# Summing the first eight chunks of an input projection with the input channels as outer loop, beside modulation tiles laid out by column

## The chip, the cores and the metric

The kernel runs as one program on all 8 cores of one Trainium2 chip. Every core computes the whole first block and the shared parts of the second; each core owns 32 of the 256 tokens of the output. The metric is the device time of the slowest core in microseconds, as the median of several runs; lower is better.

## The reference, cut to what matters

A transformer layer with a gated delta rule and sparse attention comes first, a second layer with retention, block attention and product-key experts follows. The change is in the first steps of the first layer:

```
mod = silu(c) @ ada_w + ada_b                      # 1024 -> 6 x 1024
shift1, scale1, gate1, shift2, scale2, gate2 = split(mod, 6)
h = rmsnorm(x, norm1_w) * (1 + scale1) + shift1    # 256 tokens x 1024
proj = h @ w_in                                    # 24 chunks of 128 columns, and 20 small columns
qkv = silu(causal_dwconv(concat(gq, gk, gv)))      # 12 chunks: 4 q, 4 k, 4 v
...                                                # delta rule (a triangular inverse in 7 levels), sparse attention
x = x + gate1 * (mix @ w_out)
x = x + gate2 * ffn(rmsnorm(x, norm2_w) * (1 + scale2) + shift2)
```

So a product of the first projection needs shift1 and scale1 of its input channels; gate1, shift2, scale2 and gate2 are needed later.

## The kernel before

**Transposed activations.** Tokens lie along the free dimension: `x`, `tmp`, `hhi`, `hlo` are [128 channels, 8, 256 tokens]. Products are made in three parts (`products`, L399): the weight and the input are each split in a high and a low part, and high*high, high*low and low*high are summed. ScalarE makes a weight tile's high part (`split_hi`, L385), VectorE its low part (`split_lo`, L393), both into one of three buffers.

**The stream.** All weights come as 512 KB tiles [128, 1024] in the order of the list `STREAM`, issued by SP alone (L480). Tile g goes into slot g % 8 of a ring as long as the first stages run, and SP waits, in order, until the tile that is 8 places earlier has been used. For a modulation tile that is `ada_used` (TensorE), for a split tile it is `lo_made` (VectorE):

```
used = {"ada": ada_used, "raw": raw_used, "split": lo_made}
```

**Modulation.** `ada_w` is 48 tiles: 6 rows of the result (shift1, scale1, gate1, ...) times 8 groups of input channels. `ada_product` (L557) makes four matmuls of 256 columns side by side in four column groups; after 8 tiles a row is complete, VectorE copies it (`row_kept`), and `mod_sum` turns it into columns. The first 16 tiles (rows 0 and 1) stand ahead of everything else, and all of shift1 and scale1 is known before the norm's output is made. Rows 2 and 3 lie between chunks of the projection, row 4 in four groups of two tiles between the levels of the inverse (`ada_late`), row 5 ahead of the second norm.

**The projection.** A "win" tile holds one chunk: 128 output columns with all 1024 input channels. `segment_T` (L411) runs 8 x 3 products into one half bank and hands the chunk to ScalarE, which copies it twice for the 12 chunks that have a convolution (`cv`, `proj`). VectorE makes three taps of each convolution (`conv`). Chunks 0 to 19 are one loop per engine. Between the chunks each engine has smaller steps at fixed places: on TensorE `small_products` (the 20 small columns) after chunk 3, `decay_sums` after 8, `head_sums` after 16, `values_turned` after 18, `key_products` after 19; on ScalarE the list `between`; on VectorE the list in `win(j)`.

**The late stage.** After chunk 19 the levels of a triangular inverse (`level_x`, `level_y`), the sparse attention, chunks 20 to 23 and the modulation row 4 alternate on TensorE in an order written out by hand. Each engine works through its own queue in order and waits for semaphores.

## Time and profile before

| | |
|---|---|
| runs shown | 699.12, 701.48, 704.06 us, median 701.48 |
| profiled execution | 704.68 us, span of the slowest core (core 1) 702.8 us |
| spans of the cores | 684.7 to 702.8 us |
| TensorE busy | 566.0 us, 81% of the span |
| VectorE, ScalarE, GpSimd busy | 376.7, 309.4, 82.8 us |
| DMA | 166.99 MB, mean 238 GB/s |

All rows below are of core 1 in this one execution. Times are microseconds from the start of its span. PE is TensorE, PEld its weight loads, DVE VectorE, ACT ScalarE, POOL GpSimd, SP the engine that issues the weight transfers. PEclk is the share of the full TensorE clock of 2.4 GHz that was granted; 0.50 is the lower level, 1.2 GHz.

### The profile page before, as it was taken

The numbers are of one execution on the slowest core, as the hardware profiler recorded it, in microseconds if no ns is written. First come the engines' busy times: TensorE is split into PE (matmuls) and PEld (weight loads), VectorE is DVE, ScalarE is ACT, GpSimd is POOL, SyncE is SP. The second block draws the span as 40 slices with busy tenths as digits, with TensorE's granted clock in tenths as the row PEclk, the third lists the DMA queues.
The fourth block names the chain that finished last, engine by engine and source line by source line (L and its number), as shares of the span: only waits on it lengthen the run. The fifth ranks groups of instructions, "written<-read, shape, count | busy, mean of one in ns | idle before, by whom it ended". The sixth has DMA issues, their size and how long they took to land.

```text
span 702.8 us, 12544 instructions; the slowest of 8 cores (684.7 to 702.8 us)
## 1 busy us (share of the span) xinstructions
PE 566.0 (81%) x5303; PEld 468.0 (67%) x5303; DVE 376.7 (54%) x639; ACT 309.4 (44%) x545; POOL 82.8 (12%) x91
## 2 busy tenths in 40 slices
PE   4659999989888999999999999979999773000465
PEld 3259888978775889999999899968867431000111
DVE  0065754557555558888888544484324008876100
ACT  3044556726156446666666533355222011766100
POOL 0010000000000000000000200010000003888730
PEclk9758999999899999999999999998878665555556
DMA  8997769257320699966656398529799993999994
GB/s 268 336 298 229 219 215 314 92 156 263 100 87 0 194 333 339 334 206 212 190 180 183 112 303 287 210 95 286 247 308 343 327 318 102 311 339 330 328 332 181
DMA packets 46281, 166.99 MB, mean 238 GB/s; under 512 B 5432, under 2 KB 5744, under 8 KB 46096
## 3 DMA queue, kind: packets, MB, share of 16 engines
q1 hardware_dynamic: 36000, 130.57, 56.8%
q0 software_dynamic: 10224, 35.60, 15.4%
q8 instruction: 42, 0.69, 0.4%
q14 instruction: 15, 0.12, 0.1%
HBM read 166.01 MB, written 0.14 MB: 236 GB/s over the span
## 4 chain that ended last, share of the span: by engine, by line
PE 65%; POOL 10%; DMA 8%; DVE 7%; ACT 5%; issue 4%; SPq 1%; DVEq 0%; POOLq 0%; ACTq 0%
PE ps L402 15%; PE ps L403 14%; PE ps L404 14%; PE ps L935 6%; POOL more L527 4%; DMA wrows<-in_v,idx 3%; PE ps L1003 3%; POOL raw L527 2%; DMA spare<-in_w_ada 2%; POOL wrows L527 2%; PE ps L562 2%; DMA raw<-in_w_win 2%; POOL vrows L527 1%; DVE tmp L1523 1%; PE ps L535 1%
## 5 line engine op out<-in xcount | busy, mean ns | idle before, releaser
L402 PE MATMUL ps<-hhi,whi 128*128 128x256 f32 x672 | 200.9, 299 | 9.4 <-DVE hlo L1521 6.2
L403 PE MATMUL ps<-hlo,whi 128*128 128x256 f32 x672 | 194.2, 289 | 0.0
L404 PE MATMUL ps<-hhi,wlo 128*128 128x256 f32 x672 | 194.0, 289 | 0.0
L402 PEld LDWEIGHTS ps<-hhi,whi 128*128 128x128 f32 x672 | 133.2, 198 | 18.2 <-issue 10.3
L403 PEld LDWEIGHTS ps<-hlo,whi 128*128 128x128 f32 x672 | 133.6, 199 | 0.7 <-issue 0.5
L404 PEld LDWEIGHTS ps<-hhi,wlo 128*128 128x128 f32 x672 | 133.5, 199 | 0.0
L397 DVE TENSOR_TENSOR wlo<-raw,whi 128x1024 fp32r<-128x1024 f32 x50 | 61.0, 1223 | 57.9 <-ACT whi L391 57.8
L397 DVE TENSOR_TENSOR wlo<-more,whi 128x1024 fp32r<-128x1024 f32 x45 | 54.9, 1223 | 31.6 <-ACT whi L391 31.6
L391 ACT ACTIVATE whi<-raw 128x1024 fp32r<-128x1024 f32 x50 | 52.7, 1056 | 36.5 <-DMA raw<-in_w_win 20.9
L1110 PE MATMUL ps<-wrows,wsel 128*32 128x256 f32 x64 | 6.8, 552 | 70.4 <-DVE wsel L2036 68.1
L391 ACT ACTIVATE whi<-more 128x1024 fp32r<-128x1024 f32 x45 | 47.4, 1053 | 25.3 <-PE ps L404 25.3
L1110 PEld LDWEIGHTS ps<-wrows,wsel 128*32 128x32 f32 x64 | 1.9, 137 | 74.8 <-DVE wsel L2036 68.9
L402 PE MATMUL ps<-ahi,whi 128*128 128x256 f32 x176 | 49.6, 282 | 1.4 <-DVE alo L1850 1.4
L404 PE MATMUL ps<-ahi,wlo 128*128 128x256 f32 x176 | 49.5, 281 | 0.0
L403 PE MATMUL ps<-alo,whi 128*128 128x256 f32 x176 | 49.5, 281 | 0.0
L1391 ACT ACTIVATE uc<-ps,upc 128x256 f32<-128x256 f32 x44 | 24.9, 565 | 45.2 <-PE ps L404 45.1
L1490 ACT ACTIVATE prod<-prod 128x1024 f32<-128x1024 f32 x32 | 33.8, 1057 | 16.6 <-DVE prod L2032 15.9
L402 PEld LDWEIGHTS ps<-ahi,whi 128*128 128x128 f32 x176 | 33.1, 188 | 1.9 <-DVE alo L1850 1.9
L403 PEld LDWEIGHTS ps<-alo,whi 128*128 128x128 f32 x176 | 33.1, 188 | 0.0
L404 PEld LDWEIGHTS ps<-ahi,wlo 128*128 128x128 f32 x176 | 33.1, 188 | 0.0
L1838 DVE SCALAR_TENSOR_TENSOR uc<-ps,upc,uc 128x255 f32<-128x255 f32 x44 | 21.1, 480 | 14.4 <-ACT uc L1391 14.3
L562 PE MATMUL ps<-raw,csl 128*32 128x256 f32 x288 | 23.3, 428 | 6.0 <-DMA raw<-in_w_ada 6.0
(465 smaller groups left out, 918.3 us busy)
## 6 DMA issues: line engine op xcount, KB each, us to landing
raw<-in_w_ada SPq DMA_DIRECT2D x36, 512.0 KB, 9.0
more<-in_w_up SPq DMA_DIRECT2D x28, 512.0 KB, 10.8
raw<-in_w_win SPq DMA_DIRECT2D x20, 512.0 KB, 8.1
raw<-in_w_up SPq DMA_DIRECT2D x14, 512.0 KB, 16.7
more<-in_w_down SPq DMA_DIRECT2D x12, 512.0 KB, 4.3
more<-in_w_ada SPq DMA_DIRECT2D x8, 512.0 KB, 10.8
late<-in_w_pq SPq DMA_DIRECT2D x8, 512.0 KB, 17.8
raw<-in_w_cmp SPq DMA_DIRECT2D x7, 512.0 KB, 4.6
```

Of the source, the lines that this page charges most:

```text
L391: act.activation(whi[:, half(g), :], tile(g), ACT.Copy).then_inc(hi_made, 1)
L397: dve.tensor_tensor(wlo[:, half(g), :], tile(g), whi[:, half(g), :].bitcast(f32), sub).then_inc(lo_made, 1)
L402: pe.matmul(o, wh, bh, start=start, stop=False, skip_group_check=True)
L403: pe.matmul(o, wh, bl, start=False, stop=False, skip_group_check=True)
L404: return pe.matmul(o, wl, bh, start=False, stop=stop, skip_group_check=True)
L527: pool.indirect_dma_start(row(n), None, A["u" if n < GATHERS else "v"], bass.IndirectOffsetOnAxis(idx[:, c:c + 1], 0)).then_inc(rows_loade ...
L562: last = pe.matmul(o[group(j), :], csl[:, r % KC:r % KC + 1].to_broadcast([P, OWN]), tile(g)[:, j * QW:(j + 1) * QW], start=r % KC == 0, s ...
L935: last = pe.matmul(ps[group(j), bank_, 0:QW], lhs(k % per_set), tile(g)[:, j * QW:(j + 1) * QW], start=k % per_set == 0, stop=k % per_set ...
L1003: last = pe.matmul(o, htok[:, u, c * P:(c + 1) * P], weights(u), start=u == 0, stop=u == TT - 1)
L1391: act.activation(uc[:, j % 4, :], chunk_bank(g), ACT.Identity, bias=w[:, 3:4], scale=w[:, 2:3]).then_inc(S("up_scaled"), 1)
L1490: act.activation(prod[:, c % 2, :], prod[:, c % 2, :], ACT.Copy, accum_out=dots[:, c:c + 1]).then_inc(S("dot_made"), 1)
L1838: dve.scalar_tensor_tensor(o[:, 1:SEQ], b[:, 0:SEQ - 1], w[:, 1:2], o[:, 1:SEQ], mul, add).then_inc(S("up_tap"), 1)
```

## The change

What it does:

- The 8 "win" tiles of the chunks 0 to 7 (q and k of the delta rule) become 8 "wk" tiles, each with one group of 128 input channels and all 1024 columns of these chunks. The products of tile c need only channel group c of the normed input. They go into four whole banks (0 to 3), which four matmuls with zeros open before, and all eight chunks are complete after the last tile.
- Rows 0 and 1 of the modulation are laid out anew: tile 2c holds shift1 of channel group c, tile 2c+1 scale1 of group c, each for all 1024 inputs. `ada_columns` makes 8 matmuls of 128 columns per tile, VectorE copies, `columns_summed` makes two columns of them, and `chunk_factors` and `chunk_normed` make gain, shift and the normed input of group c.
- The stream begins with two modulation tiles and one weight tile, eight times over.
- ScalarE copies the four banks afterwards (`front_kept`), two chunks at a time; VectorE makes two convolutions per chunk in chunks 8 to 13. The small steps move to later chunks: `small_products` after chunk 8, `decay_sums` after 13.
- Row 2 of the modulation lies after chunks 9 to 12, two tiles each. Rows 3 and 4 both lie in the late stage, in four groups of four tiles, in bank 4, and are copied and turned together. "win" tiles are counted from chunk 8 on, so chunk 21 is "win" tile 13.

The diff, cut; the lines left out rename counters, move the small steps of ScalarE and VectorE as told, and adapt `mod_kept` and `mod_sum` to counts that are passed in:

```diff
-STREAM = [("ada1", 16), ("win", 4)] + [("ada2", 1), ("win", 1)] * 8
-STREAM += [("ada2", 2), ("win", 1), ("ada2", 2), ("win", 1), ("ada2", 2), ("win", 1), ("ada2", 2), ("win", 5), ("tok", 2), ("win", 1), ("cmp", 8)]
-STREAM += [("ada2", 2), ("win", 1), ("ada2", 2), ("win", 1), ("ada2", 2), ("win", 1), ("ada2", 2), ("wout", 8), ("up", 2), ...
+FRONT = KC
+STREAM = [("ada1", 2), ("wk", 1)] * KC + [("win", 4)] + [("ada2", 2), ("win", 1)] * 4 + [("win", 4), ("tok", 2), ("win", 1), ("cmp", 8)]
+STREAM += [("ada2", 4), ("win", 1)] * 3 + [("ada2", 4), ("wout", 8), ("up", 2), ...
 # TensorE
+            def ada_columns(c):
+                for i in range(2):
+                    g = T["ada1"][2 * c + i]
+                    wait_loaded(pe, g)
+                    for k in range(KC):
+                        last = pe.matmul(ps[group(k % GROUPS), 5 + c % 2, i * P:(i + 1) * P], csl[:, k:k + 1].to_broadcast([P, OWN]), tile(g)[:, k * P:(k + 1) * P],
+                                         start=k < GROUPS, stop=k >= GROUPS, skip_group_check=True)
+                    last.then_inc(ada_used, 1)
+            def columns_summed(c):
+                pe.wait_ge(S("ada_kept"), c + 1)
+                for i in range(2):
+                    last = pe.matmul(ps[:, 7, 2 * c + i:2 * c + i + 1], modr[:, c % 2, i * P:(i + 1) * P], block_of[:, 0:1], start=True, stop=True)
+                last.then_inc(S("mod_summed"), 1)
+            def front_products(c, part):
+                g = T["wk"][c]
+                if part == 0:
+                    pe.wait_ge(S("h_lo"), c + 1)
+                    pe.wait_ge(lo_made, nth(g))
+                for i in range(part * FRONT // 2, (part + 1) * FRONT // 2):
+                    last = products(pe, g, ps[:, i // 2, (i % 2) * SEQ:(i % 2 + 1) * SEQ], slice(i * P, (i + 1) * P), hhi[:, c, :], hlo[:, c, :], False, False)
+                    if c == KC - 1 and i % 2 and i < FRONT - 1:
+                        last.then_inc(S("front_bank"), 1)
+                if part:
+                    last.then_inc(tile_used, 1)
+            pe.wait_ge(S("zeros0_made"), 1)
+            for b in range(FRONT // 2):
+                pe.matmul(ps[:, b, :], hlo[:, 6, 0:P], hlo[:, 6:8, :].rearrange("p a b -> p (a b)"), start=True, stop=False, skip_group_check=True)
             pe.wait_ge(S("c_silu"), 1)
-            for n in range(2):
-                for k in range(KC):
-                    ada_product(KC * n + k, ps[:, 1 + n, 0:QW])
-                mod_sum(n, ps[:, 3, KC * n:KC * (n + 1)], modr[:, n, :])
-            win_products = segment_T(pe, "win", hhi, hlo, "win_kept", norm=0)
+            ada_columns(0)
+            ada_columns(1)
+            columns_summed(0)
+            columns_summed(1)
+            for c in range(KC - 3):
+                front_products(c, 0)
+                ada_columns(c + 2)
+                front_products(c, 1)
+                columns_summed(c + 2)
+            front_products(KC - 3, 0)
+            front_products(KC - 3, 1)
+            ada_columns(KC - 1)
+            front_products(KC - 2, 0)
+            columns_summed(KC - 1)
+            front_products(KC - 2, 1)
+            front_products(KC - 1, 0)
+            front_products(KC - 1, 1)
+            win_products = segment_T(pe, "win", hhi, hlo, "win_kept", count0=FRONT, norm=0)
             def win(j):
-                win_products(j)
-                if 1 <= j <= 8:
-                    ada_early(2 * KC + j - 1, 1)
-                if 10 <= j <= 13:
-                    ada_early(3 * KC + 2 * (j - 10), 2)
-                if j == 3:
+                win_products(j - FRONT)
+                if j == 8:
                     small_products()
-                if j == 8:
+                if 9 <= j <= 12:
+                    for r in range(2 * (j - 9), 2 * (j - 8)):
+                        ada_product(2 * KC + r, ps[:, 5, 0:QW])
+                if j == 13:
                     decay_sums()
...
-            ada_late(4 * KC, 2)
+            ada_late(3 * KC, 4)
             level_x(2)
...
-            ada_late(4 * KC + 2, 2)
+            ada_late(3 * KC + 4, 4)
             level_x(3)
             compressed()
-            ada_late(4 * KC + 4, 2)
+            ada_late(4 * KC, 4)
             level_y(3)
...
-            ada_late(4 * KC + 6, 2)
+            ada_late(4 * KC + 4, 4)
 # ScalarE
             norm_squares(0)
+            act.wait_ge(S("zf0_made"), 1)
+            act.activation(hlo[:, 6:8, :], rs[:, 2:4, :], ACT.Copy).then_inc(S("zeros0_made"), 1)
+            split_hi(act, T["wk"][0])
             act.wait_ge(S("eps_made"), 1)
             norm_root(0)
-            for g in range(LEAD):
-                split_hi(act, T["win"][g])
-            norm_out(0)
+            def front_kept(b):
+                if b < FRONT // 2 - 1:
+                    act.wait_ge(S("front_bank"), b + 1)
+                else:
+                    act.wait_ge(tile_used, nth(T["wk"][-1]))
+                for i in range(2):
+                    j = 2 * b + i
+                    act.activation(cv[:, j, :], ps[:, b, i * SEQ:(i + 1) * SEQ], ACT.Identity, scale=prm[:, 32 + 4 * j + 3:32 + 4 * j + 4])
+                act.activation(proj[:, 2 * b:2 * b + 2, :].rearrange("p a b -> p (a b)"), bank(b), ACT.Copy).then_inc(S("win_kept"), 2)
+            for c in range(KC):
+                norm_hi(0, c)
+                split_hi(act, SPLITS[c + 1])
+            split_hi(act, SPLITS[KC + 1])
+            h_made(0)
+            h_made(4)
+            front_kept(0)
-            between = {1: [lambda: h_made(0)], 2: [lambda: h_made(4)], 4: [small_kept], 6: [gates], 9: [sums_kept], 11: [decays],
-                       12: [silu_qk], 13: [silu_v], 16: [head_roots], 18: [sparse_squares, values_kept], 19: [keys_kept]}
+            between = {8: [lambda: front_kept(1), lambda: front_kept(2)], 9: [lambda: front_kept(3), small_kept], 11: [gates], 12: [silu_qk], 14: [sums_kept, silu_v],
+                       16: [decays, head_roots], 18: [sparse_squares, values_kept], 19: [keys_kept]}
 # VectorE
+            def columns_kept(c):
+                dve.wait_ge(ada_used, 2 * c + 2)
+                dve.tensor_copy(modr[:, c % 2, :], ps[:, 5 + c % 2, 0:QW]).then_inc(S("ada_kept"), 1)
+            def chunk_factors(c):
+                dve.wait_ge(S("mod_summed"), c + 1)
+                dve.tensor_tensor(shifts[:, 0, c:c + 1], ps[:, 7, 2 * c:2 * c + 1], prm[:, 104 + c:105 + c], add)
+                link(dve.scalar_tensor_tensor(gains[:, 0, c:c + 1], ps[:, 7, 2 * c + 1:2 * c + 2], gains[:, 1, c:c + 1], prm[:, c:c + 1], add, mul))
+            def chunk_normed(c):
+                dve.scalar_tensor_tensor(tmp[:, c, :], x[:, c, :], gains[:, 0, c:c + 1], rs[:, 0, :], mul, mul).then_inc(S("norm_scaled"), 1)
+                split_lo(dve, T["wk"][c])
+                dve.wait_ge(S("h_hi"), c + 1)
+                dve.scalar_tensor_tensor(hlo[:, c, :], tmp[:, c, :], shifts[:, 0, c:c + 1], hhi[:, c, :].bitcast(f32), add, sub).then_inc(S("h_lo"), 1)
+            columns_kept(0)
+            chunk_factors(0)
+            columns_kept(1)
+            dve.wait_ge(S("norm_root"), 1)
+            chunk_normed(0)
+            for c in range(1, KC):
+                chunk_factors(c)
+                chunk_normed(c)
+                if c < KC - 1:
+                    columns_kept(c + 1)
             for g in range(LEAD):
                 split_lo(dve, T["win"][g])
...
-                split_lo(dve, ahead(T["win"][j]))
-                if 1 <= j <= CONV:
-                    conv(j - 1)
+                split_lo(dve, ahead(T["win"][j - FRONT]))
+                if j <= 13:
+                    conv(2 * (j - FRONT))
+                    conv(2 * (j - FRONT) + 1)
...
-            row_kept(4, modr[:, 0, :], ps[:, 4, 0:QW])
+            row_kept(4, flat(modr[:, :, :]), ps[:, 4, :])
 # host layout
+    ada1 = g["ada_w"][:, :2 * D].reshape(KC, P, 2, KC, P).transpose(3, 2, 1, 0, 4).reshape(2 * KC, P, TILE)
-        "ada1": ada[:RAW1], "ada2": ada[RAW1:], "win": _chunks(np.concatenate([gq, gk, gv, nq, ks, kw, kc, vc, gz], 1)),
+        "ada1": ada1, "ada2": ada[RAW1:], "wk": np.concatenate([gq, gk], 1), "win": _chunks(np.concatenate([gv, nq, ks, kw, kc, vc, gz], 1)),
```

## Rows read from the trace of the kernel before

**Rows 1.** The page, part 4: shares of the chain that ended last, by engine.

```profile
PE 65%; POOL 10%; DMA 8%; DVE 7%; ACT 5%; issue 4%; SPq 1%; DVEq 0%; POOLq 0%; ACTq 0%
```

**Rows 2.** Windows of the front: us, busy us of each engine, PEclk, DMA share, GB/s.

```profile
20.00:44.20 24.20, 11.46 (x96) 4.02 (x88) 5.57 (x14) 3.38 (x5) 3.42 (x6) 0.62 1.00 333
...
44.20:49.30 5.10, 5.07 (x20) 4.77 (x21) 4.76 (x13) 3.53 (x7) 0.00 (x0) 0.50 1.01 344
```

**Rows 3.** Order of time, TensorE in the front: start us, us, instructions, idle before.

```profile
16.44 2.36 PE L562 MATMUL ps<-raw,csl 128*32 128x256 f32 x40
...
34.70 1.08 PE L562 MATMUL ps<-spare,csl 128*32 128x256 f32 x8 [0.27 <-DMA spare<-in_w_ada]
...
44.23 0.55 PE L402 MATMUL ps<-hhi,whi 128*128 128x256 f32 x1 [2.50 <-DVE hlo L1521]
```

**Rows 4.** Order of time, TensorE from the first projection chunks to the late stage.

```profile
56.48 0.64 PE L562 MATMUL ps<-raw,csl 128*32 128x256 f32 x8
...
60.12 0.64 PE L562 MATMUL ps<-raw,csl 128*32 128x256 f32 x8
...
60.69 4.78 PE L587 MATMUL ps<-wsm,tmp 128*128 128x20 f32 x32
...
70.41 0.64 PE L562 MATMUL ps<-raw,csl 128*32 128x256 f32 x8
...
81.31 0.64 PE L562 MATMUL ps<-raw,csl 128*32 128x256 f32 x8
...
132.58 0.49 PE L626 MATMUL ps<-kbT,proj 128*128 128x128 f32 x2 [0.58 <-DVE kbT L1616]
...
200.15 0.61 PE L570 MATMUL ps<-cst,modr 128*128 128x4 f32 x4 [0.50 <-DVE modr L1536]
```

**Rows 5.** Order of time of four engines in the late stage; a transfer's us to landing.

```profile
151.93 1.94 PE L697 MATMUL ps<-raw,blk 128*16 128x128 f32 x64
...
155.64 0.64 PE L562 MATMUL ps<-raw,csl 128*32 128x256 f32 x8 [1.14 <-DMA raw<-in_w_ada]
...
170.06 1.15 PE L722 MATMUL ps<-Xs,TTh 64*64 64x64 f32 x32
...
163.54 1.06 ACT L391 ACTIVATE whi<-raw 128x1024 fp32r<-128x1024 f32 x1 [1.43 <-DMA raw<-in_w_win]
...
169.01 1.22 DVE L397 TENSOR_TENSOR wlo<-raw,whi 128x1024 fp32r<-128x1024 f32 x1
...
156.34 14.25 SPq L482 DMA_DIRECT2D raw<-in_w_ada  x2
...
raw<-in_w_cmp SPq DMA_DIRECT2D x1, 512.0 KB, 4.6
```

**Rows 6.** Order of time, VectorE in the first projection.

```profile
52.97 1.51 DVE L1566 SCALAR_TENSOR_TENSOR cv<-proj,prm,cv 128x255 f32<-128x255 f32 x3
...
98.18 1.66 DVE L1594 TENSOR_SCALAR DT<-gcB,gsm 128x128 f32<-128x128 f32 x8
...
128.72 1.22 DVE L1613 TENSOR_TENSOR proj<-proj,rs 128x1024 f32<-128x1024 f32 x1
...
132.44 2.35 DVE L397 TENSOR_TENSOR wlo<-raw,whi 128x1024 fp32r<-128x1024 f32 x2
```

**Rows 7.** Order of time, ScalarE in the first projection.

```profile
100.28 1.06 ACT L1200 ACTIVATE DT<-DT 128x1024 f32<-128x1024 f32 x1
...
102.58 1.05 ACT L391 ACTIVATE whi<-raw 128x1024 fp32r<-128x1024 f32 x1
...
108.42 1.05 ACT L1212 ACTIVATE proj<-cv 128x1024 f32<-128x1024 f32 x1
...
112.58 1.06 ACT L391 ACTIVATE whi<-raw 128x1024 fp32r<-128x1024 f32 x1
...
122.54 1.11 ACT L1219 ACTIVATE rs<-ps,epsc 128x1024 f32<-128x1024 f32 x1 [3.69 <-PE ps L608]
...
126.51 1.04 ACT L391 ACTIVATE whi<-raw 128x1024 fp32r<-128x1024 f32 x1
```

More of the change, by code:

```diff
@@ L660, in win @@
                     key_products()
-            tiles("win", win, 0, FIRST_FILL)
+            for j in range(FRONT, FIRST_FILL):
+                win(j)
             def tok(j):
@@ L849, in _ @@
             scores_second(1)
-            mod_sum(4, ps[:, 4, QW:QW + KC], modr[:, 0, :])
+            for n in range(2):
+                mod_sum(KC + 2, ps[:, 4, KC * n:KC * (n + 1)], modr[:, n, :])
             level_x(6)
@@ L1255, in win @@
                     step_()
-            tiles("win", win, 0, FIRST_FILL)
+            for j in range(FRONT, FIRST_FILL):
+                win(j)
             def tok_split(j):
@@ L1660, in win @@
                     products_decayed()
-            tiles("win", win, 0, FIRST_FILL)
+            for j in range(FRONT, FIRST_FILL):
+                win(j)
             def blocks():
```

83 lines of the change are left out of this document (35 added, 48 removed).

## The prediction

> **What bounds the kernel now.** The page comes first: the chain that ended last is TensorE for two thirds [rows 1]. So whatever moves its work to an earlier time is worth something, if nothing else takes its place. Then the windows of the front: from 20 to 44.2 us TensorE is busy for 11.46 of 24.20 us at 0.62 of its clock, while the DMA is at its full share [rows 2]. The order of time shows why: the sixteen modulation tiles are awaited one after another, the last is used at 34.70, and the first product starts at 44.23, released by VectorE's low half of the normed input [rows 3]. From there to the end of the first stage TensorE is busy all the time [rows 4]. Later it alternates with the levels of the triangular inverse. Two resources are thus idle where the other works: TensorE in the front, and the DMA in the later stages, where only the ring of eight slots holds it back [rows 5]. The change buys the first with the second.
>
> **The front.** Terms on TensorE. A chunk of 24 products with one modulation tile repeats every 60.12 - 56.48 = 3.64 us, of which the tile is 0.64: a chunk costs 3.0 us at full clock [rows 4]. A column tile is eight matmuls of 128 columns in four column groups, the form of the compression tile, which takes 1.94 / 4 = 0.49 us [rows 5]; a pair is 1.0. A column sum is like a modulation sum, 0.61 with its fill [rows 4]; I take 0.5. Nothing moves ahead of 16.44, where the modulation products start now [rows 3]. Opening four banks with zeros is four matmuls of 512 columns, at most twice the 256 of a product each, about 1 us; two pairs, 2.0; then a sum, VectorE's factors (0.5, an estimate for two linked small operations), a copy, the scaled chunk, its low weights (1.22 [rows 5]) and its low half, where each pass over 256 columns is put at 0.4 to 0.5 like a convolution tap, 1.51 / 3 [rows 6]. The first product starts near 23.4 instead of 44.2.
>
> From there the order is: half a chunk, a pair, half a chunk, a sum. Eight chunks 24.0, six pairs 6.0, six sums 3.0. The clock has fallen by then: now it stands at 0.50 (the 1.2 GHz level) for the 5.1 us after the first product and then rises [rows 2]; the same once costs 2.1 us. Before the last chunk TensorE has nothing but half a chunk while VectorE makes factors, scaled chunk, low weights and low half (about 2.7): 1.4 of waiting. Sum 36.5, so the eight chunks end at 59.9, against 81.31 now [rows 4]: 21.4 us ahead.
>
> What could hold this: the DMA. A tile takes 1.5 to 1.6 us at 333 GB/s [rows 2], three to a chunk are 4.7, and a chunk with its pair and its sum needs 4.5 of TensorE. The last modulation tile lands near 45.6 where now it is 34.7 [rows 3], but TensorE's late start leaves it about 4 us behind the DMA throughout, which pays for the waits. A weight tile's slot is freed by VectorE's low split some 5 us after landing, and the ring is 8 tiles or 12 us deep; even. VectorE has 3.1 us per chunk, ScalarE 1.6: both hidden. POOL's six transfers of constants wait for all sixteen modulation tiles and so start near 51 instead of 36. Six small transfers stand against the 11 us until the small products ask at 62.5; I cost them at nothing, and up to 2 us if they land behind the ring's tiles.
>
> **The middle, up to the key products.** Now this takes 132.58 - 81.31 = 51.3 us [rows 4]. Added in it are the small products, which now lie ahead: 4.78 us of 20-column matmuls, after which a chunk takes until 70.41, so 5.0 instead of 3.0, as at the low clock [rows 4]: 6.8. Gone from it are two modulation tiles and a sum, 1.5, and the 1.0 of waits of now. Its work is 55.6 us. But ScalarE and VectorE have more in less time: each convolution is 1.51 [rows 6], and two per chunk plus a split are 4.2 against 3.0 to 4.1 on TensorE. Three places wait. Chunk 10 waits for the copies of all four front banks, the last of which ScalarE can only make after chunk 9: 1.2. The decay sums wait for VectorE: 0.8. The long one starts at the end of chunk 14. ScalarE copies the sums (1.0, a pass over 1024 columns like a split), makes the values' SiLU, squares and loads a table (112.58 - 108.42 = 4.2) and splits (1.0); VectorE splits (1.2) and makes the differences (1.7); ScalarE makes decays (102.58 - 100.28 = 2.3), roots (126.51 - 122.54 = 4.0) and a split (1.0); VectorE splits (1.2), decays (1.2) and scales the heads (132.44 - 128.72 = 3.7) [rows 6, 7]. With the small steps between them that is 22.5 to 23. TensorE has 20.1 of work beside it (five chunks, the head sums, the turned values): 2.9 of waiting. Sum 4.9. The middle is 60.5 instead of 51.3, and the key products start 21.4 - 9.2 = 12.2 us earlier. Bounds: 5 us less where ScalarE's queue is worse than I see, 4 more where these waits are covered.
>
> **The late stage.** Eight modulation tiles are moved here, and each group is four instead of two, ahead of each projection tile in SP's queue. All in the time of before:
> - First group. Two tiles were waited for until 155.64 [rows 5]. From there to the landing of the projection tile that ScalarE waits for at 163.54 are four tiles, so 2.0 us each; with 1.9, the fourth lands at 159.4: 3.7 later, the two extra products (0.53 each) within it.
> - Second group: loaded, two more tiles, 1.1.
> - Third group. Its third tile now falls into the slot of projection chunk 21, counted through the ring. Already now SP stands 14.25 us at such a tile until VectorE has split that chunk at 169.01 [rows 5], but that tile belongs to the last group and costs nothing. Now TensorE needs it right after the compressed values. VectorE splits only after level 3's first half, which the first two groups delay by 4.8; it was 0.6 behind then and waits now, so it splits from 173.2 to 174.4. One tile on an idle queue takes 4.6 us from issue [rows 5]: 179.1, its neighbour 1.0 more, the product 0.5. Level 3's second half starts at 180.6 instead of 170.06 [rows 5], so all three groups cost 10.5. Behind the waiting transfer in SP's queue stand chunk 23 and the fourth group, needed 10 us later; behind the waiting matmul, the whole inverse.
> - ScalarE's split of chunk 22 stands ahead of the exponential of the compression, and that tile is four tiles later: near 170. It releases at 171.4, just before TensorE asks: nothing more.
> - Fourth group 1.1 to 1.5, the wider copy 0.3.
>
> Together 12.1, between 9 (all transfers 1.5 us per tile, 3.6 alone) and 14. I let none of it come back, since the levels behind it follow from one another.
>
> The page "DMA: Bandwidth & Descriptors" of the Trainium skill (section "Anatomy of one DMA — SWDGE (gpsimd) path") puts a DMA of GpSimd at 2.0 us plus its bytes over 436 GB/s, which for such a tile is an estimate of 3.2 us; by that the third group would end 1.4 us sooner. The trace's own landing time is 4.6 [rows 5], and the sum uses that.
>
> **The sum.** -12.2 + 12.1 = 0. The profiled execution took 704.7 us; it stays there. It is 3.2 above the median of the runs shown; the forecast as a median is 701.5. Behind this stage everything is shifted as one: nothing there is changed but a counter.
>
> **Rivals.**
> - *Slower: the clock never gets up in the front.* TensorE waits a little at every chunk and mixes in column sums of one column. For it: 0.62 of the clock in 20 to 44.2 with short waits for each tile [rows 2]; the fall after the small products. Against: one modulation tile per chunk does not bring it down [rows 4], and at the low clock a chunk with its pair and sum takes some 7 us against 4.7 of DMA, so TensorE would be busy without pause, as after 44.23, when it rose. Each chunk at the low clock costs 2.1; it decides once four or more are, and all eight would be 15 more than forecast: 716. Chance 0.18. The Trainium skill, "TensorE: Matmul & The Clock Gate" (section "HAM oscillation — how this bites in real kernels"), says that a loop which waits for DMA at each tile along the sum starts each tile cold. By that rule it is the 716; the rows above show both behaviours.
> - *Slower: the ring starves in the front*, since a slot waits for VectorE instead of for TensorE alone: 1 us per chunk, 709. Chance 0.06.
> - *Faster: the other engines don't hold the middle*, and the third group's tiles land sooner: 4 and 3.5 us back, 693 to 695. For it: TensorE has hardly a wait on them now [rows 4]. Chance 0.22.
> - *It doesn't do what it says*: the eight chunks end near 81 again because each waits for its own shift and gain. That is the first rival at its worst; VectorE's 3.1 us a chunk speak against it.
>
> **Chances.** The forecast 0.54 (697 to 707), the others as above. A change of 1% is about what a measurement of this kernel can tell. Faster by over 1%: 0.23, within 1%: 0.54, slower by over 1%: 0.23. The range takes in the faster rival and the first half of the clock's: 692 to 711.
>
> **What the profile after would show.** First product at 23 to 24; clock up by 29; eighth chunk done at 60; small products behind it; key products near 120; a wait of about 5 us for a modulation tile in the third late group, SP held by VectorE's split; level 3's second half 2 us earlier than before at most. It is wrong if the late group has no such wait, if the clock in 25 to 60 is under 0.9, or if the key products stand at 124 or later.

## The result, and the profile after

The changed kernel took 701.97 us (median of 20 runs, 698.96 to 749.98) against 699.73 us (20 runs, 693.75 to 747.77) of the kernel before on the same chips: a ratio of 1.0054, with a 95% interval of 1.0034 to 1.0074. The forecast was 701.5. A second comparison, told below, gave 1.0083 (1.0047 to 1.0120). The change costs 0.5% by the one and 0.8% by the other, and both intervals lie above 1.

The profiled execution of the changed kernel took 708.01 us, with core 5 the slowest (span 706.1); the rows here are of core 5 where nothing else is said. Because two dies seldom run alike, "core median" below is the median span of all cores on dies whose four cores all show a mean granted clock above 0.86; disturbed dies are left out of it, but not of the milestones of a profile, which are medians over its eight cores.

The page's part 4, the chain that ended last, by engine; TensorE's share is about what it was [rows 1]:

```profile
PE 67%; ACT 9%; issue 8%; DMA 7%; DVE 6%; DVEq 1%; SPq 0%; POOL 0%; ACTq 0%
```

The same windows as [rows 2] (the columns are as there):

```profile
20.00:44.20 24.20, 22.05 (x250) 20.19 (x251) 13.60 (x32) 7.51 (x10) 0.00 (x0) 0.86 0.98 299
44.20:49.30 5.10, 5.10 (x68) 4.77 (x67) 3.28 (x9) 1.57 (x2) 0.00 (x0) 1.00 1.01 329
```

TensorE was busy for 11.46 of these 24.2 us before and is for 22.05 now, and its mean clock went from 0.62 to 0.86. The order of time shows it beginning, where [rows 3] had the modulation tiles one by one:

```profile
17.84 1.95 PE L580 MATMUL ps<-raw,csl 128*32 128x128 f32 x64
...
21.16 0.61 PE L587 MATMUL ps<-cst,modr 128*128 128x1 f32 x4 [0.83 <-DVE modr L1616]
23.09 0.58 PE L403 MATMUL ps<-hhi,whi 128*128 128x256 f32 x1 [1.32 <-DVE hlo L1627]
...
56.88 0.38 PE L403 MATMUL ps<-hhi,whi 128*128 128x256 f32 x1 [0.89 <-DVE hlo L1627]
```

The first product starts at 23.09 instead of 44.23, and the last of the eight chunks at 56.88, so they end near 59.9 instead of 81.31 [rows 4]. Between these two rows TensorE waits once, for the 0.89 us of the last row. The middle, by the same view:

```profile
64.95 5.33 PE L632 MATMUL ps<-wsm,tmp 128*128 128x20 f32 x32 [2.07 <-DMA sel<-in_c_sel]
74.71 1.07 PE L563 MATMUL ps<-raw,csl 128*32 128x256 f32 x16
76.93 0.36 PE L403 MATMUL ps<-hhi,whi 128*128 128x256 f32 x1 [1.15 <-ACT proj L1230]
...
123.77 0.49 PE L671 MATMUL ps<-kbT,proj 128*128 128x128 f32 x2 [1.79 <-DVE kbT L1699]
```

The first of these lines holds a wait that [rows 4] has not: the constants from POOL land late. The key products start at 123.77, where the slowest core of before had them at 132.58. The late stage, TensorE first, then SP's queue and VectorE, is where [rows 5] answer:

```profile
150.00 0.64 PE L563 MATMUL ps<-raw,csl 128*32 128x256 f32 x8 [1.31 <-DMA raw<-in_w_ada]
153.33 1.08 PE L563 MATMUL ps<-raw,csl 128*32 128x256 f32 x8 [2.69 <-DMA raw<-in_w_ada]
154.34 1.98 PE L748 MATMUL ps<-Tm,BT 64*64 64x64 f32 x32
...
173.47 1.08 PE L563 MATMUL ps<-raw,csl 128*32 128x256 f32 x8 [4.05 <-DMA raw<-in_w_ada]
174.76 1.08 PE L563 MATMUL ps<-raw,csl 128*32 128x256 f32 x8 [0.21 <-DMA raw<-in_w_ada]
175.77 1.97 PE L759 MATMUL ps<-Xs,TTh 64*64 64x64 f32 x32
...
150.70 19.86 SPq L483 DMA_DIRECT2D raw<-in_w_ada  x4
...
168.51 1.22 DVE L398 TENSOR_TENSOR wlo<-raw,whi 128x1024 fp32r<-128x1024 f32 x1
```

Read it from below. VectorE splits chunk 21 from 168.51; only then does SP, which had been held for 19.86 us, issue the third tile of the third group; it lands at 173.47. TensorE waits 4.05 us for it. On the eight cores this wait is 5.64, 3.93, 5.36, 4.56, 3.74, 4.05, 5.33 and 4.11 us. And the products behind both waits have become longer: 32 products of one inversion level take 1.97 to 1.98 us, where they took 1.15 [rows 5]. The windows of core 2 give the clock for it (us, TensorE's busy us, PEclk, DMA share, GB/s):

```profile
160.00:172.00 12.00, 5.63 (x87) 0.71 0.56 134
172.00:185.00 13.00, 11.40 (x140) 0.76 0.32 107
```

### The profile page after: what moved, and what is told of

It is laid out like the page before. It is cut to its first block, busy times and chain, and to the rows that moved or that the text cites. A ratio compares the mean times of both kernels' runs of the same rounds, so it can differ in the third digit from the quotient of the medians.

```text
span 706.1 us, 12872 instructions; the slowest of 8 cores (692.5 to 706.1 us)
## 1 busy us (share of the span) xinstructions
PE 549.3 (78%) x5459; PEld 474.1 (67%) x5459; DVE 381.4 (54%) x659; ACT 309.7 (44%) x542; POOL 80.5 (11%) x91
## 4 chain that ended last, share of the span: by engine, by line
PE 67%; ACT 9%; issue 8%; DMA 7%; DVE 6%; DVEq 1%; SPq 0%; POOL 0%; ACTq 0%
PE ps L403 14%; PE ps L405 14%; PE ps L404 14%; ACT prod L1550 5%; PE ps L973 4%; DMA raw<-in_w_pq 3%; PE ps L1148 2%; PE ps L1041 2%; DMA raw<-in_w_ada 2%; PE ps L536 2%; PE ps L563 1%; DMA sel<-in_c_sel 1%; PE ps L580 1%; DMA x<-in_xT 1%; PE ps L748 1%
## 5 line engine op out<-in xcount | busy, mean ns | idle before, releaser
L398 DVE TENSOR_TENSOR wlo<-raw,whi 128x1024 fp32r<-128x1024 f32 x52 | 63.2, 1221 | 37.8 <-ACT whi L392 37.7
L392 ACT ACTIVATE whi<-raw 128x1024 fp32r<-128x1024 f32 x52 | 54.7, 1055 | 29.8 <-PE ps L405 17.1
L2111 DVE TENSOR_TENSOR prod<-more,hrep 128x1024 f32<-128x1024 f32 x12 | 14.7, 1225 | 20.1 <-ACT prod L1550 19.0
## 6 DMA issues: line engine op xcount, KB each, us to landing
more<-in_w_up SPq DMA_DIRECT2D x28, 512.0 KB, 10.7
```

What stands on the lines that cost most here:

```text
L392: act.activation(whi[:, half(g), :], tile(g), ACT.Copy).then_inc(hi_made, 1)
L398: dve.tensor_tensor(wlo[:, half(g), :], tile(g), whi[:, half(g), :].bitcast(f32), sub).then_inc(lo_made, 1)
L2111: dve.tensor_tensor(prod[:, c % 2, :], row(c), hrep[:, :, :].rearrange("p a b -> p (a b)"), mul).then_inc(S("u_multiplied"), 1)
```

## The experiments

The table has the start of the key products, the stretch from there to the products with the finished inverse ("late"), in us, by the medians of eight cores in one profiled execution ("late" is the difference of two such medians); the core median less that of before on the same chip; and the ratio of times to before with its 95% interval. "—" stands where too few runs could be compared.

| kernel | key products | late | core median | ratio |
|---|---|---|---|---|
| before | 131.4 | 74.2 | 0 | 1 |
| changed | 122.8 | 89.9 | | 1.0054 (1.0034 to 1.0074) |
| changed, second time | 121.0 | 87.8 | +4.0 | 1.0083 (1.0047 to 1.0120) |
| row 3 in the middle | 131.9 | 74.0 | -0.6 | — |
| late groups alone | 132.2 | 86.1 | +12.2 | 1.0178 (1.0103 to 1.0253) |
| third group parted | 120.8 | 82.3 | -3.0 | — |
| two waits filled | 121.4 | 88.3 | +1.4 | 1.0056 (0.9997 to 1.0114) |
| constants earlier | 118.1 | 91.7 | +0.1 | 1.0016 (0.9989 to 1.0043) |
| both groups parted, constants earlier | 117.9 | 81.0 | -6.0 | 0.9902 (0.9876 to 0.9928) |
| row 3 in the middle, earlier | 127.0 | 73.9 | -5.7 | 0.9928 (0.9908 to 0.9947) |
| three waits filled | 119.7 | 88.6 | +1.4 | 1.0020 (0.9989 to 1.0052) |
| sums first | 115.1 | 80.9 | -10.7 | 0.9868 (0.9829 to 0.9906) |
| sums and silu | 116.3 | 82.2 | -8.4 | 0.9874 (0.9841 to 0.9907) |
| before's front, groups parted | 131.3 | 81.2 | +5.2 | — |

**Row 3 back in the middle.** The new front with the old late stage:

```
-                if 9 <= j <= 12:
-                    for r in range(2 * (j - 9), 2 * (j - 8)):
-                        ada_product(2 * KC + r, ps[:, 5, 0:QW])
+                if 9 <= j <= 14:
+                    first = (0, 3, 6, 8, 11, 14, 16)
+                    for r in range(first[j - 9], first[j - 8]):
+                        ada_product(2 * KC + r, ps[:, 5, QW * (r // KC):QW * (r // KC + 1)])
...
-            ada_late(3 * KC, 4)
+            ada_late(4 * KC, 2)
```

(the other late groups, the stream, the copies and the sums accordingly; VectorE adds the modulation at chunk 16, as before.)

> The new front kept, row 3 of the modulation put back into the middle (tiles 3, 3, 2, 3, 3, 2 behind chunks 9 to 14), late groups of two tiles as before. In the changed kernel, medians of the eight cores: key products 8.6 us earlier than before, last V product 10.3 us later, so 18.9 us lost behind the key products. Theory A (the late groups of four cost those us, by the wait for the third group's tiles and by the lower TensorE clock behind each wait): the eight tiles add 8.8 us to the middle, of which up to 4.9 us lie in waits that TensorE has there anyway, so key products at 127 to 131.5; behind them everything runs as before, third-group wait under 1.5 us and granted clock 0.95 or more in 145 to 172; time 0 to 5 us under before, ratio 0.993 to 1.000. Rival B (what is lost behind the key products comes from the front's new order itself, for instance the split tiles' halves or the stream): key products as above, late stage still some 10 us longer, ratio 1.008 or more. Rival C (the middle covers nothing, and loses more by VectorE): key products at 132 to 136, ratio 1.001 to 1.007.

The late stage is back at 74.0 us: rival B falls, the loss behind the key products belongs to the groups of four. But the key products stand at 131.9, as in before: the front's 21 us are wholly given back in the middle. TensorE's waits of core 2 from 58 to 134 us (total us, times, longest) say to whom in part:

```profile
PE ps L653 <- DVE mod L1602: 4.4, 1, 4.4
PE ps L632 <- DMA sel<-in_c_sel: 2.0, 1, 2.0
PE ps L671 <- DVE kbT L1700: 1.8, 1, 1.8
```

The 4.4 us are of this experiment's own making: VectorE's addition stands too late. The 131.9 us lie between A's range (up to 131.5) and C's (from 132); the core median, 0.6 us under before, goes with A.

**The late groups alone.** The front of before, row 3 in late groups of four:

```
-                if 10 <= j <= 13:
-                    ada_early(3 * KC + 2 * (j - 10), 2)
...
-            ada_late(4 * KC, 2)
+            ada_late(3 * KC, 4)
```

> The kernel before with one part of the change: row 3 leaves the middle for late groups of four tiles, front as before. Theory A: key products some 8 to 9 us earlier than before where TensorE was the bound in the middle (122.5 to 125 in the median core), behind them the same loss as in the changed kernel (15 to 19 us, third-group wait of 4 us or more, clock under 0.9 in 145 to 185), so 6 to 11 us slower than before: ratio 1.009 to 1.016. Rival B (the late loss belongs to the front): late loss at most the 5.5 us of eight extra products less what they leave in the middle, ratio 0.995 to 1.002.

Late, +11.9 us; core median +12.2; ratio 1.0178, just above A's range; rival B falls here too. But half of theory A missed: the key products did not come earlier at all. TensorE's waits of core 2 in the same stretch, ScalarE there, and the same ScalarE window of core 2 before (us, busy us, PEclk, DMA share, GB/s):

```profile
PE ps L402 <- DVE wlo L397: 3.6, 3, 1.9
...
100.00:110.00 10.00, 9.95 (x11) 1.00 0.52 156
...
100.00:110.00 10.00, 9.91 (x15) 1.00 0.98 305
```

With the old front ScalarE is busy for 9.95 of these 10 us without row 3 and for 9.91 with it, and eight tiles of 0.64 us of TensorE lie beside its chain. Without them TensorE waits 3.6 us for VectorE's low halves, which wait in their turn for ScalarE's high halves, and runs from 110 to 120 at 0.83 of its clock. So row 3 cost next to nothing where it was, and costs 12 us where it went. The third group has the same wait as in the changed kernel, here of core 2:

```profile
175.92 1.08 PE L562 MATMUL ps<-raw,csl 128*32 128x256 f32 x8 [4.06 <-DMA raw<-in_w_ada]
177.18 1.08 PE L562 MATMUL ps<-raw,csl 128*32 128x256 f32 x8 [0.18 <-DMA raw<-in_w_ada]
```

With the control below this makes a two by two table of core medians, each against before on its own chip: both old 0, only the late stage new +12.2, only the front new -0.6, both new +4.0. Beside the new late stage the new front is worth 12.2 - 4.0 = 8.2 us.

**The third group parted.**

```
             compressed()
-            ada_late(4 * KC, 4)
+            ada_late(4 * KC, 2)
             level_y(3)
             win(21)
+            ada_late(4 * KC + 2, 2)
             level_x(4)
```

> The changed kernel with the third late group parted: two tiles where it stands, the other two behind chunk 21, stream unchanged. Theory A (wait and clock both cost): the wait of 4 to 5.6 us for the third tile goes, and with it the 1.2 GHz stretch behind it (32 products at 1.97 instead of 1.15 us, twice, and chunk 21), so 5 to 8 us faster than the changed kernel: ratio to before 0.994 to 0.999. Rival D (the wait is latent elsewhere: the tiles' arrival bounds the stage, and the wait reappears behind chunk 21 or at chunk 22): 0 to 2 us faster, ratio 1.003 to 1.007.

TensorE's order of time on core 4:

```profile
163.28 1.15 PE L759 MATMUL ps<-Xs,TTh 64*64 64x64 f32 x32
...
168.36 1.07 PE L563 MATMUL ps<-raw,csl 128*32 128x256 f32 x16
169.36 1.15 PE L748 MATMUL ps<-Tm,BT 64*64 64x64 f32 x32
```

No wait stands here at either pair, and the inversion's 32 products are at 1.15 us. So it is on cores 0, 2 and 7; on cores 1, 3, 5 and 6 waits of 1.1 to 1.8 us in all are left at the second pair, where the changed kernel had 3.9 to 6.6 at the same two tiles. The level behind it runs at 1.15 us on all eight. The late stage has 82.3 us instead of 87.8 to 89.9. The two executions that can be compared took 688.98 and 691.61 us, against 692.5 to 699.5 of seven of before, and the core median is 7 us below that of the changed kernel (-3.0 against +4.0). That is theory A; what came back of the wait behind chunk 21, as D has it, is the small part. The transfer could not be brought forward, since its slot depends on chunk 21's split, but its user could be put behind that chunk.

**Two waits filled.** The clock by itself:

```
+                    for _ in range({3 * KC + 1: 8, 3 * KC + 3: 16, 4 * KC + 2: 28}.get(r, 0)):
+                        pe.matmul(ps[:, 3, 0:SEQ], hhi[:, 0, 0:P], hhi[:, 0, :], start=True, stop=True)
                     ada_product(r, ...)
```

> The changed kernel with products of zero effect (128x256 each, into a bank nobody reads then) put in front of the tiles for which TensorE waits: 8 and 16 in the first late group, 28 in the third. They fill some 3 us of a wait of 4 to 5.6 us, and some 2.6 us of waits of 2.7 to 4 us. Nothing arrives earlier by it. Theory A with the clock as a term of its own: the products behind the waits run at 2.4 GHz (1.15 instead of 1.97 us for 32 products of an inversion level), 3 to 4 us faster than the changed kernel, ratio to before 0.999 to 1.002. Rival E (the clock's fall costs nothing since something else ends last, or a fill like this doesn't hold the clock): ratio 1.004 to 1.008, as the changed kernel or some tenths slower.

The cores of one execution make two groups. Core 4 first, then core 5:

```profile
162.26 3.61 PE L778 MATMUL ps<-hhi 128*128 128x256 f32 x28
166.25 0.64 PE L563 MATMUL ps<-raw,csl 128*32 128x256 f32 x8 [0.38 <-DMA raw<-in_w_ada]
167.55 0.64 PE L563 MATMUL ps<-raw,csl 128*32 128x256 f32 x8 [0.66 <-DMA raw<-in_w_ada]
168.12 1.15 PE L759 MATMUL ps<-Xs,TTh 64*64 64x64 f32 x32
174.28 0.40 PE L795 MATMUL ps<-sqc,cst 128*128 128x16 f32 x2
```

```profile
164.10 3.61 PE L778 MATMUL ps<-hhi 128*128 128x256 f32 x28
169.54 0.64 PE L563 MATMUL ps<-raw,csl 128*32 128x256 f32 x8 [1.83 <-DMA raw<-in_w_ada]
171.64 0.64 PE L563 MATMUL ps<-raw,csl 128*32 128x256 f32 x8 [1.46 <-DMA raw<-in_w_ada]
172.20 1.93 PE L759 MATMUL ps<-Xs,TTh 64*64 64x64 f32 x32
```

On core 4 the fill takes most of the wait, the level runs at 1.15 us, and from the fourth tile to the compression's sum it is 174.28 - 167.55 = 6.73 us; cores 0, 3 and 7 have 6.73, 6.73 and 6.72. On core 5, with 1.83 and 1.46 us left to wait, the clock fell: 1.93 us for the same 32 products and 8.27 to the sum; cores 1, 2 and 6, with 1.6 to 2.3 us left at the third tile, have 7.65 to 9.43. In the changed kernel, where nothing fills it, all eight cores have 8.36 to 9.32 there, 8.87 in the median, and 7.70 to 8.70, 8.35 in the median, in its second profile below. So the clock behind the third group costs 1.6 to 2.1 us by itself (8.35 or 8.87 less 6.73). The time does not decide it: 1.0056 lies in rival E's range, and its interval holds 1, the range of theory A and the changed kernel's 1.0054. The core median, +1.4 against +4.0, goes A's way.

**The changed kernel again,** unaltered, as a control:

> The changed kernel once more, unaltered, for its core spans beside those of the kernel before on the same chip. Where the changed kernel's loss behind the key products (some 10 us in the median core at the last V product) is real, the median core is 5 to 8 us above the median core of before, while the slowest core, which sets the time, is only 2 to 6 us above: ratio 1.003 to 1.008. If the difference of the medians came from the two profiled executions alone, medians lie within 3 us of each other.

The median of its runs is 701.22 against 695.55, the core median 692.7 against 688.7. The loss is real, in the cores as in the time; the 4.0 us are less than the 5 expected at least, and less than the 10 that the first two profiles had suggested.

**The constants earlier.** `pool.wait_ge(ada_used, RAW1)` became `pool.wait_ge(ada_used, 12)`.

> The changed kernel with one number altered: the small constants are issued when 12 modulation tiles have been used instead of 16. Theory F (the 2.1 to 2.7 us for which the small products wait are on the path that sets the end): the wait goes, decay sums and key products 2 us earlier, 1.5 to 2.5 us faster than the changed kernel. Rival G (the constants' bytes take the place of the front's own tiles, or the middle waits for ScalarE instead): the eighth chunk ends up to 1.5 us later, or the wait for the head sums grows, and the time stays within 1 us of the changed kernel.

Core 5 in order of time:

```profile
62.49 3.64 PE L632 MATMUL ps<-wsm,tmp 128*128 128x20 f32 x32
69.02 1.07 PE L563 MATMUL ps<-raw,csl 128*32 128x256 f32 x16
```

No wait, 3.64 us instead of 5.33, and the next tiles 6.5 us after the start instead of 9.8: on this core the wait had cost its 2.1 us and 3.2 more behind it. The granted clock from 65 to 75 us is 1.00 here and 0.66 in the changed kernel. That is the best case. Only core 7 shares the 1.00; the six others have 0.62 to 0.86 in this stretch, with no wait ahead of the small products either. Core 4 (us, TensorE's busy us, PEclk, DMA share, GB/s):

```profile
65.00:75.00 10.00, 8.86 (x69) 0.83 0.51 157
```

So the clock falls behind the 20-column products on most cores even without a wait, and the wait makes it worse. The key products come 2.9 us earlier than in the control. In this profile the late stage gives that back (91.7 against 87.8), but the core median is 3.9 us lower than the control's, and the interval lies below the control's (it overlaps with that of the first comparison, 1.0034 to 1.0074). Faster, as F has it; by how much is not settled by this run.

**Both groups parted, constants earlier.** As above, and

```
-            ada_late(3 * KC, 4)
+            ada_late(3 * KC, 2)
             level_x(2)
             pe.wait_ge(S("vtok_made"), TT)
             win(20)
+            ada_late(3 * KC + 2, 2)
```

> The changed kernel with both late groups that wait parted (the first: two tiles where it stands, two behind chunk 20; the third: two and two behind chunk 21) and the constants issued earlier. Parting the third group alone took the last V product from 694.5 to 681.6 us in the median core. Theory A: the first group's waits of 2.7 to 4 us and the 1.2 GHz stretch behind them (32 products at 1.97 instead of 1.15 us, some products of chunk 20) go too: 2 to 5 us under the kernel with the third group parted, 2 us more by the constants; ratio to before 0.982 to 0.990. Rival H (the first group's tiles are bound by the transfers, which run at a share of 0.93 to 0.99 in 145 to 160): the wait moves behind chunk 20 and only the constants give something, ratio 0.988 to 0.993.

0.9902 lies in H's range and just outside A's. The first group's waits did go: from the key products to the first scores it is 30.6 us by the medians, where it was 36.8 with the third group alone. But 4.0 of these 6.2 us are lost again before the compression's sum (19.4 us instead of 15.4). A new wait of some 2 us for VectorE, shown below, is one part of that; the rest stays open. The late stage takes 81.0 us, 1.3 less than with the third group alone; the constants give the other 2.9 at the key products. This kernel is 1.8% faster than the changed one (0.9902 / 1.0083) and has the same instructions, but for one number that GpSimd waits for, in another order.

**Row 3 in the middle, earlier.** Tiles 3, 3, 3, 3, 4 behind chunks 9 to 13, VectorE's copy at chunk 14, its addition ahead of the differences, and the constants earlier.

> Row 3 in the middle as in the first experiment, but its tiles end behind chunk 13 (3, 3, 3, 3, 4), its copy stands at chunk 14 and the modulation's addition ahead of the differences on VectorE, where TensorE waited 4.4 us for it; constants issued earlier. Theory I (in the first experiment the front's gain was lost in the middle to exactly these waits, 4.4 and 2.3 us): key products at 124 to 127 instead of 131.9 in the median core, late stage as before, ratio to before 0.989 to 0.995. Rival C (sixteen modulation tiles in the middle bring ScalarE's or VectorE's chain to the fore wherever they stand): key products at 129 to 132, ratio 0.996 to 1.003.

Theory I: key products at 127.0, late stage 73.9, ratio 0.9928. So the front's gain is to be had with either place for row 3; parted late groups are no worse than the middle.

**Three waits filled.** Sixteen idle products ahead of the small products, and 8, 18 and 33 in the late groups; constants late as in the changed kernel.

> The changed kernel with all its tiles and constants where they are, and products of zero effect in three of TensorE's waits: 16 ahead of the small products (a wait of 2.1 to 2.7 us), 8 and 18 ahead of the third and fourth tile of the first late group (0.7 to 2.9 us each), 33 ahead of the third tile of the third group (3.7 to 5.6 us). Nothing arrives earlier. Theory K (a wait costs its length and, behind it, products at 1.2 GHz until the clock is back): small products 3.6 instead of 5.3 to 6.2 us and chunk 9 in 3 instead of some 6 us, so decay sums 2 to 4 us earlier (87 to 89 in the median core); behind the third group 32 products in 1.15 instead of 1.97 us; together 3 to 6 us faster than the changed kernel, ratio to before 0.998 to 1.002. Rival E (the clock falls whatever fills the wait, or what it gives is waited for elsewhere): decay sums at 90 or later, ratio 1.004 to 1.009.

Core 0 in order of time:

```profile
60.47 2.08 PE L629 MATMUL ps<-hhi 128*128 128x256 f32 x16
62.39 3.64 PE L634 MATMUL ps<-wsm,tmp 128*128 128x20 f32 x32
70.41 1.07 PE L563 MATMUL ps<-raw,csl 128*32 128x256 f32 x16
```

The small products start at 63.2 in the median core, when the constants are there, as in the changed kernel (63.9 and 62.9), and yet the decay sums are at 88.6 instead of 91.7 and 90.7. From the start of the one to the start of the other it is 25.4 to 25.5 us here on seven of the eight cores, and 27.8 and 27.1 in the median core of the two profiles of the changed kernel: 1.6 to 2.3 us of clock. That part of theory K is shown. The time, 1.0020 against 1.0054 and 1.0083, and the core median, +1.4 against +4.0, point the same way, but the intervals overlap a little, and two of the eight cores in the profile (4 and 7) still had 32 products of a level at 1.97 and 1.89 us.

**Sums first.** The kernel with both groups parted left two waits of which VectorE was the cause. TensorE's waits on core 4 from 58 to 205 us, and below them VectorE ahead of the copy for which it waits:

```profile
PE ps L787 <- DVE hid L1793: 2.0, 1, 2.0
PE ps L653 <- DVE gsm L1675: 1.8, 1, 1.8
...
100.99 1.23 DVE L398 TENSOR_TENSOR wlo<-raw,whi 128x1024 fp32r<-128x1024 f32 x1 [7.26 <-ACT whi L392]
102.13 0.16 DVE L1603 TENSOR_TENSOR mod<-ps,prm 128x8 f32<-128x8 f32 x1
102.21 0.16 DVE L1675 COPY gsm<-ps 128x8 f32<-128x8 f32 x1
```

VectorE stood 7.26 us before a split, with a copy of 0.16 us behind it that needed none of that.

```
             def win(j):
+                if j == 15:
+                    mod_kept(2, KC + 1, ps[:, 5, 0:KC])
+                    differences()
+                    identities()
                 split_lo(dve, ahead(T["win"][j - FRONT]))
...
-            compressed()
             ada_late(4 * KC, 2)
+            compressed()
```

> The kernel with both late groups parted and the constants earlier, and VectorE's modulation addition, copy of the sums, differences and identities ahead of the split of chunk 17, for which it waited 7.3 us on ScalarE while TensorE waited 1.8 us for that copy; the third group's first two tiles ahead of the compressed products, where TensorE waited 2.0 us for VectorE. Theory L (these waits are on the path that sets the end): head sums without wait, key products 1.8 to 3.5 us earlier (114.5 to 116 in the median core), 1 us more behind the third group; 2 to 4 us faster, ratio to before 0.984 to 0.988. Rival M (ScalarE's chain of exponentials sets the key products, and the first late group's tiles come when they come): ratio 0.989 to 0.992.

Theory L: head sums without a wait (`99.44`, in the lines below), key products 2.8 us earlier, ratio 0.9868 with 0.9829 to 0.9906, the best kernel of this study. Its interval overlaps with that of the kernel that it came from (0.9876 to 0.9928). The gain is the first half of the edit: the wait before the compressed products is gone too, but the late stage takes 80.9 us as against 81.0.

```profile
93.78 0.17 DVE L1603 TENSOR_TENSOR mod<-ps,prm 128x8 f32<-128x8 f32 x1 [1.16 <-PE ps L571]
93.86 0.15 DVE L1675 COPY gsm<-ps 128x8 f32<-128x8 f32 x1
...
99.44 3.60 PE L653 MATMUL ps<-sq,cst 128*128 128x512 f32 x8
```

**Sums and silu.** `14: [sums_kept, silu_v]` became `14: [sums_kept], 15: [silu_v]`.

> As the kernel before in this list, and ScalarE's silu of the values with its squares and table load moved from chunk 14 to chunk 15, so that chunk 17's upper half is made ahead of them. Theory L: TensorE's 1.6 us wait for a lower half at chunk 17 goes, up to 1.5 us faster than without this edit. Rival: the head sums wait for the squares instead (they end some 2.5 us later than now), 0 to 2 us slower than without it.

0.9874, not told from 0.9868; its core median is 2.3 us higher and its key products 1.2 us later, as the rival said.

**The front of before with parted groups.**

> The front of before with row 3 in late groups of four, the first and the third group parted as in the kernel that stands at a ratio of 0.990: so that kernel without the new front. Theory N (the new front is worth what it gives at the key products, 131.4 in before against 117.9 there, once the late stage no longer waits): key products at 131 to 132 in the median core, from there to the last inverse's product (74.2 us in before, 81.0 in the kernel with parted groups) 80 to 82 us, so 6 to 8 us slower than before, ratio 1.008 to 1.012. Rival O (the parted groups alone give the gain, and the new front little): ratio 0.990 to 1.000.

Key products at 131.3, late stage 81.2, core median +5.2; the one execution that can be compared took 701.22 us. That is theory N, with a core median below its 6 to 8 us: with the late stage mended alike, the new front and the earlier constants together make 11 us of difference (+5.2 here, -6.0 with both).

## Why the prediction came out, and where its steps did not

The time was forecast at 701.5 and measured at 701.97, but the forecast was "no change" from 701.48, and 20 runs put before at 699.73: the change costs 2 to 6 us that the sum did not have. It had 12.2 us of gain at the key products and 12.1 of loss behind them. The two profiles have 8.6 and 10.4 of gain, and 15.7 and 13.6 of loss. So both halves of the sum came out worse than said, by 1.5 to 3.6 us each, and that the median lies within half a microsecond of the forecast is luck: the kernel before was 1.8 us faster than the three runs that the forecast started from.

- *Front: right.* First product 23.09 (23.4 said), clock 1.00 from 30 us on (29 said), a wait of 0.89 before the last chunk (1.4), end of the eighth chunk at 59.9 (59.9). The first rival, the clock that never rises, did not occur: it was 1.00 from 30 to 60 us on all cores. But neither did the rival's condition, a little wait at every chunk: once started, TensorE waits only before the last chunk (and for 0.6 us more on core 1). That short waits leave the clock alone is not shown by this.
- *"I cost them at nothing, and up to 2 us if they land behind the ring's tiles": wrong.* The constants landed late on every core, 1.1 to 2.7 us in the first profile (2.07 on core 5), 0.7 to 2.2 in the second. The step named this bound and took its other end. What it did not have is the second half of the price, 1.6 to 2.3 us of lower clock behind the wait. A slow clock behind the small products was in the sum already (6.8), read from core 1 alone. There they took 4.78 us [rows 4] at a PEclk of 0.76, with no wait ahead of them; cores 0, 2, 3, 4 and 6 of the same execution took 3.75. Without the wait they take 3.64 on five of eight cores, but the chunk behind them is still slow on most.
- *Middle: nearly right.* Chunk 10 waits 1.15 (1.2 said). The decay sums have no wait (0.8), while the chain through ScalarE and VectorE costs 1.6, 1.8 and 1.8 at a low half, the head sums and the key products, 5.2 in place of 2.9. Together 6.4 instead of 4.9, and with the 2.1 for the constants that is 3.6 us, about what the first profile lacks of the 12.2.
- *Late stage: right in mechanism, too small in size.* SP held by chunk 21's split, the third tile late by "about 5" (3.7 to 5.6): as said. The total was put at 12.1 with an upper bound of 14; the profiles have 15.7 and 13.6. From the key products to the first scores it is +4.7 and +5.2 (3.7 for the first group), from there to the compression's sum +9.7 and +7.9 (1.1 and 5.7 for the second and third group). The term that was missing is again the clock: behind the third group 1.6 to 2.1 us, shown by the filled waits, and a like stretch behind the first group on the cores that wait longest. Level 3's second half was to start 2 us earlier than before at most, by the sum at 180.6 - 12.2 = 168.4; it starts at 175.77 on core 5, 5.7 us later than the 170.06 of [rows 5]. With the front of before, the late groups alone cost 12.2 us, the size that was forecast; why they cost less there than behind the new front is not settled.
- *"None of it comes back": right.* From the finished inverse to the last V product it is 478.6 us before, 481.7 and 478.5 in the changed kernel, by the medians.
- *Rivals.* The faster one asked for tiles that land sooner; they did not. The ring did not starve in the front. Of the three signs of being wrong none came, but one only just: the key products stand at 122.8 in the median core, at 123.77 on core 5 and at 124.7 on core 6, where 124 was the bound.

The forecast used the fall of the clock where [rows 2] and [rows 4] showed it, behind the first product and behind the small products, and nowhere else. The Trainium skill, "TensorE: Matmul & The Clock Gate" (section "HAM oscillation — how this bites in real kernels"), describes a loop whose wait for DMA at every step makes TensorE start each step at the low clock. By that rule the late groups lose clock at their waits, and the trace agrees at the long ones (0.71 and 0.76 on core 2 around a wait of 5.36 us). The prediction weighed the rule for the front, where TensorE turned out not to wait at every step, so the 1.00 there speaks neither for it nor against it.

## What to carry to other kernels

An early gain survives only as far as the first place where something else is due: before moving work out of a stage, see whether it is covered there (row 3 was, by ScalarE), and whether its new place has its operands; the use of a transfer whose ring slot is freed by a later step belongs behind that step. Price a wait of TensorE at its length plus what runs slower behind it, here 1.6 to 2.3 us where the clock fell. And read such a price on more than one core: the slow products that the forecast took from core 1 were fast on five of the eight. And look in every in-order queue for a short instruction that others need behind a long wait that it doesn't need: taking a 0.16 us copy and what belongs to it out from behind such a wait brought the key products 2.8 us forward.

## What the runs showed of the hardware

- The granted clock reacts to idle times of a microsecond or two, but not always. With waits of 0.3 to 0.7 us left behind 28 filling products, four cores stayed at 2.4 GHz; with 1.83 and 1.46 us left, core 5 of the same execution had 0.57 of the clock from 172 to 176 us, 1.2 GHz for most of it. In the run with three waits filled, core 5 had 1.60 and 0.66 us left at the same tiles and still ran the level behind them at 1.15 us, and so did core 3 of the kernel with the third group parted behind a wait of 1.55 us. Where it turns is not shown.
- The clock can fall with no wait at all: TensorE ran 32 products of 20 columns without a pause before and after them, and they took 3.75 us on five cores of the kernel before, but 4.78, 4.72 and 4.16 on cores 1, 5 and 7 (PEclk 0.76 on core 1). The length follows the clock and not the narrow shape; what makes it fall there on some cores and not on others stays open.
- Products of zero effect in a wait gave back 1.6 to 2.3 us (16 of them ahead of the small products) and 1.6 to 2.1 us (28 ahead of the third group, where they left little to wait). Neither of the two kernels with such products is told apart from the changed kernel by its time.
- From 60 to 110 us TensorE was busy for all 50 us in before (cores 2 and 3), and yet taking eight tiles of 0.64 us out of the stretch up to the key products did not bring these forward (131.4 and 132.2 us), since ScalarE was busy for 9.9 of the 10 us from 100 on: busy all the time is not the same as being the bound.
